# One partition-group sum per tile instead of two, and the scaling and transposes of the next tile moved to the second half of a block

### What does this kernel compute?

```python
def even_layer(h, w_in, conv_w, pool_w, pool_scale, w_out):
    proj = h @ w_in                                  # 1024 -> 3072
    xa, gb, gc, za, xp, zp = jnp.split(
        proj, np.cumsum([A_WIDTH] * 4 + [B_WIDTH]).tolist(), axis=-1)
    ya = short_gated_conv(xa, gb, gc, conv_w) * jax.nn.silu(za)
    yb = multiscale_pool(xp, pool_w, pool_scale) * jax.nn.silu(zp)
    return jnp.concatenate([ya, yb], axis=-1) @ w_out

def odd_layer(h, w_in, ln_g, ln_b, w_s, b_s, w_out):
    proj = h @ w_in                                  # 1024 -> 3072
    u, v, z = jnp.split(proj, 3, axis=-1)
    v = layernorm(v, ln_g, ln_b)
    ...
    sv = jnp.einsum('hts,bnshc->bnthc', ws, vc) + b_s.T[None, None, :, :, None]
    y = u * sv.reshape(Bsz, S, C_WIDTH) * jax.nn.silu(z)
    return y @ w_out

def reference(...):
    for i in range(DEPTH):                           # DEPTH = 2
        h = rmsnorm(x, pre_norm[i])
        ...
        x = x + rmsnorm(m, post_norm[i])
```

### What was edited?

From tile 2 on there is one `ssum` for each tile, over all 16 columns, in place of two over 8 columns. It comes after all four `sq`. VectorE and GpSimd still do their `var` work in two halves of 8 columns, now one directly behind the other. In the even layer `pre` of the first two units moves from behind A 1 to behind A 2 and their `tr` to ahead of B 2; `pre` of the last two units moves from ahead of B 2 to behind it. In the odd layer the order shifts in the same way. The last two `tr` of an even-layer block and `gm` keep their places. The waits on the counts of `ssum` are adapted.

```diff
--- before.py
+++ after.py
@@ -82,18 +82,18 @@
         elif layer_of(k) == 0:
             st += head
             st += [("A", k, 0)] + nxt(("sq", 0), ("sq", 1))
-            st += [("B", k, 0)] + prv(("out", 0)) + nxt(("ssum", 0), ("var", 0)) + prv(("pvar", 0)) + [("conv", k, 0)]
+            st += [("B", k, 0)] + prv(("out", 0), ("pvar", 0)) + [("conv", k, 0)]
             st += prv(("pst", 0)) + mid1
-            st += [("A", k, 1)] + nxt(("pre", 0), ("pre", 1)) + [("conv", k, 1)]
-            st += prv(("out", 1), ("pvar", 1)) + nxt(("sq", 2)) + prv(("pst", 1)) + mid2
+            st += [("A", k, 1)] + nxt(("sq", 2)) + [("conv", k, 1)]
+            st += prv(("out", 1), ("pvar", 1)) + nxt(("sq", 3)) + prv(("pst", 1)) + mid2
             if k == 2:
                 st += [("mask", 2, 0)]
             if k == NT - 1:
                 st += [("wuz", k, h) for h in range(3)]
-            st += [("B", k, 1)] + nxt(("sq", 3), ("tr", 0))
-            st += [("A", k, 2)] + nxt(("ssum", 1), ("var", 1), ("tr", 1))
+            st += [("B", k, 1)] + nxt(("ssum", 0), ("var", 0), ("var", 1))
+            st += [("A", k, 2)] + nxt(("pre", 0), ("pre", 1))
             st += prv(("out", 2), ("pvar", 2)) + [("conv", k, 2)] + [("setup1", 2, 0), ("setup2", 2, 0)] * (k == 2)
-            st += prv(("pst", 2)) + mid3 + nxt(("pre", 2), ("pre", 3)) + [("B", k, 2)]
+            st += prv(("pst", 2)) + mid3 + nxt(("tr", 0), ("tr", 1)) + [("B", k, 2)] + nxt(("pre", 2), ("pre", 3))
             if k == NT - 1:
                 st += [("wuz", k, h) for h in range(3, 6)]
             st += [("A", k, 3)] + nxt(("tr", 2), ("tr", 3), ("gm", 0))
@@ -110,11 +110,11 @@
             st += [("V", k, 3), ("vn", k, 3)] + nxt(("sq", 0)) + [("H", k, 0), ("out", p, 1), ("pvar", p, 1)] + nxt(("sq", 1))
             st += [("S", k, 0), ("yh", k, 0), ("pst", p, 1)] + mid2 + [("wout1", k, 0)]
             st += [("S", k, 1), ("H", k, 1), ("yh", k, 1), ("wout1", k, 1)] + nxt(("sq", 2))
-            st += [("S", k, 2), ("H", k, 2), ("yh", k, 2), ("wout1", k, 2)] + nxt(("ssum", 0), ("var", 0), ("sq", 3))
-            st += [("out", p, 2), ("pvar", p, 2)] + nxt(("pre", 0), ("pre", 1)) + [("pst", p, 2)] + mid3 + [("wout1", k, 3)]
-            st += [("S", k, 3), ("H", k, 3), ("yh", k, 3)] + nxt(("tr", 0), ("ssum", 1), ("var", 1))
-            st += [("S", k, 4), ("H", k, 4), ("yh", k, 4)] + nxt(("tr", 1), ("pre", 2), ("pre", 3))
-            st += [("S", k, 5), ("H", k, 5), ("yh", k, 5)] + nxt(("tr", 2))
+            st += [("S", k, 2), ("H", k, 2), ("yh", k, 2), ("wout1", k, 2)] + nxt(("sq", 3))
+            st += [("out", p, 2), ("pvar", p, 2), ("pst", p, 2)] + mid3 + [("wout1", k, 3)]
+            st += [("S", k, 3), ("H", k, 3), ("yh", k, 3)] + nxt(("ssum", 0), ("var", 0), ("var", 1))
+            st += [("S", k, 4), ("H", k, 4), ("yh", k, 4)] + nxt(("pre", 0), ("pre", 1), ("tr", 0))
+            st += [("S", k, 5), ("H", k, 5), ("yh", k, 5)] + nxt(("pre", 2), ("pre", 3), ("tr", 1), ("tr", 2))
             st += [("out", p, 3), ("pvar", p, 3)] + nxt(("tr", 3), ("gm", 0)) + [("pst", p, 3)]
             st += [("S", k, 6), ("H", k, 6), ("yh", k, 6)]
             st += [("S", k, 7), ("H", k, 7), ("yh", k, 7)]
@@ -123,15 +123,15 @@
             st += [("V", k, 0), ("vn", k, 0)] + nxt(("sq", 0))
             st += [("V", k, 1), ("vn", k, 1)] + nxt(("sq", 1))
             st += [("out", p, 0), ("pvar", p, 0), ("pst", p, 0)] + mid1 + [("V", k, 2), ("vn", k, 2)]
-            st += [("V", k, 3), ("vn", k, 3)] + nxt(("ssum", 0), ("var", 0)) + [("out", p, 1), ("pvar", p, 1)]
-            st += [("H", k, 0), ("pst", p, 1)] + mid2 + [("S", k, 0), ("yh", k, 0)] + nxt(("pre", 0))
-            st += [("S", k, 1), ("H", k, 1), ("yh", k, 1)] + nxt(("pre", 1))
-            st += [("S", k, 2), ("H", k, 2), ("yh", k, 2)] + nxt(("tr", 0), ("sq", 2))
-            st += [("out", p, 2), ("pvar", p, 2)] + nxt(("tr", 1), ("sq", 3)) + [("pst", p, 2)] + mid3
+            st += [("V", k, 3), ("vn", k, 3)] + [("out", p, 1), ("pvar", p, 1)]
+            st += [("H", k, 0), ("pst", p, 1)] + mid2 + [("S", k, 0), ("yh", k, 0)] + nxt(("sq", 2))
+            st += [("S", k, 1), ("H", k, 1), ("yh", k, 1)] + nxt(("sq", 3))
+            st += [("S", k, 2), ("H", k, 2), ("yh", k, 2)] + nxt(("ssum", 0), ("var", 0), ("var", 1))
+            st += [("out", p, 2), ("pvar", p, 2), ("pst", p, 2)] + mid3 + nxt(("pre", 0), ("pre", 1))
             st += [("ldr", k, 2), ("ldr", k, 3)] * last
-            st += [("S", k, 3), ("H", k, 3), ("yh", k, 3)] + nxt(("ssum", 1), ("var", 1))
-            st += [("S", k, 4), ("H", k, 4), ("yh", k, 4)] + nxt(("pre", 2))
-            st += [("S", k, 5), ("H", k, 5), ("yh", k, 5)] + nxt(("pre", 3), ("tr", 2))
+            st += [("S", k, 3), ("H", k, 3), ("yh", k, 3)] + nxt(("tr", 0), ("pre", 2))
+            st += [("S", k, 4), ("H", k, 4), ("yh", k, 4)] + nxt(("tr", 1), ("pre", 3))
+            st += [("S", k, 5), ("H", k, 5), ("yh", k, 5)] + nxt(("tr", 2))
             st += ([("out", p, 3), ("pvar", p, 3)] + nxt(("tr", 3), ("gm", 0)) + [("pst", p, 3)]) * (not last)
             st += [("S", k, 6), ("H", k, 6), ("yh", k, 6)]
             st += [("S", k, 7), ("H", k, 7), ("yh", k, 7)]
@@ -417,7 +417,7 @@
                 elif part == "t":
                     e.wait_ge(d_hT, nHT[q])
                 elif part == "q":
-                    e.wait_ge(d_var, nSum1["var", q[1], q[2]])
+                    e.wait_ge(d_var, nSum1["var", q[1], 1])
                 elif part == "r0":
                     e.wait_ge(s_cterm, 4)
                 elif part == "r1":
@@ -484,9 +484,9 @@
                         chunk(6 * j + (4 if kind == "B" else 0) + i, bank(s, part), hT[par(k)],
                               k if s == ("A", k, 0) and i == 0 else None).then_inc(p_ch, 1)
                 elif kind == "ssum":
-                    e.wait_ge(a_sq, nSq["sq", k, 2 * j + 1])
+                    e.wait_ge(a_sq, nSq["sq", k, 3])
                     bank_free(s, "q")
-                    e.matmul(out=bank(s, "q")[:, 0:8], lhsT=blk, rhs=c_ss(k, 8 * j, 8 * j + 8), start=True,
+                    e.matmul(out=bank(s, "q")[:, 0:16], lhsT=blk, rhs=c_ss(k, 0, 16), start=True,
                              stop=True).then_inc(p_ss, 1)
                 elif kind == "fold":
 
@@ -674,8 +674,8 @@
                 l = layer_of(k)
                 if kind == "var" and k >= NPE:
                     lo, hi = vcols(k, j)
-                    e.wait_ge(p_ss, 2 * (k - NPE) + j + 1)
-                    e.tensor_scalar(out=c_var(k, lo, hi), in0=bank(("ssum", k, j), "q")[:, 0:8], scalar1=EPS,
+                    e.wait_ge(p_ss, k - NPE + 1)
+                    e.tensor_scalar(out=c_var(k, lo, hi), in0=bank(("ssum", k, 0), "q")[:, lo:hi], scalar1=EPS,
                                     scalar2=None, op0=ALU.add).then_inc(d_var, 1)
                 elif kind == "pre" and k < 1:
                     rows = HAL if k < 0 else 128
```

### Where does the old version spend its time?

One profiled execution on the slowest core, in us unless ns is written; L12 is line 12 of the kernel. 1 busy time (PEld: TensorE's weight loads), 2 busy tenths in 40 slices (PEclk: granted clock), 3 DMA queues, 4 the chain that ended last, 5 costly groups with the idle time before them and its releaser, 6 DMA issues.

```text
span 951.4 us, 15962 instructions; the slowest of 8 cores (945.1 to 951.4 us)
## 1 busy us (share of the span) xinstructions
PE 923.7 (97%) x4551; PEld 434.8 (46%) x4641; DVE 590.1 (62%) x993; ACT 426.6 (45%) x1103; POOL 432.2 (45%) x375
## 2 busy tenths in 40 slices
PE   7997999999999999999999999999999999999997
PEld 3443444444444444444444444444444444444443
DVE  3573786986878688687845655455554635555435
ACT  4353436346353544635346353543545455352312
POOL 5440544455344444535537355443635436255342
PEclk8998999999999999999999999999999999999999
DMA  9999233456424342442997634243352333431142
GB/s 175 178 174 228 91 131 108 155 100 197 121 71 132 112 155 67 141 123 74 201 213 152 162 134 117 72 145 89 113 133 71 129 111 100 123 133 45 47 153 111
DMA packets 61734, 121.05 MB, mean 127 GB/s; under 512 B 6592, under 2 KB 35520, under 8 KB 61520
## 3 DMA queue, kind: packets, MB, share of 16 engines
q1 hardware_dynamic: 52736, 103.10, 35.0%
q0 software_dynamic: 8912, 16.91, 12.2%
HBM read 103.34 MB, written 33.55 MB: 144 GB/s over the span
## 4 chain that ended last, share of the span: by engine, by line
PE 88%; DMA 4%; DVE 2%; issue 2%; SPq 1%; POOL 1%; ACT 1%; DVEq 0%; POOLq 0%; ACTq 0%
PE psG L430 52%; PE psO L552 21%; PE psG L512 12%; DMA ring<-x 3%; PE psG L525 2%; DMA Win<-win 1%; PE psG L552 1%; SPq L352 1%; DVE tmpw L761 1%; POOL small L917 0%; PE psG L489 0%; SPq L348 0%; ACT xs L588 0%; DVE hT L695 0%; DVE tmpc L744 0%
## 5 line engine op out<-in xcount | busy, mean ns | idle before, releaser
L430 PE MATMUL psG<-hT,Win 128*128 128x512 bf16 x2502 | 564.1, 379 | 6.9 <-DMA Win<-win 3.5
L430 PEld LDWEIGHTS psG<-hT,Win 128*128 128x128 bf16 x2560 | 247.6, 98 | 290.4 <-issue 6.0
L953 POOL TENSOR_TENSOR ring<-ring,tmpo 128x1024 f32<-128x1024 f32 x60 | 147.9, 2465 | 84.1 <-DVE tmpo L882 84.1
L552 PE MATMUL psO<-Wout,yT 128*128 128x512 bf16 x502 | 117.8, 385 | 7.3 <-DMA Wout<-wout 4.7
L663 ACT ACTIVATE tmpo<-psO 128x1024 f32<-128x1024 f32 x60 | 61.3, 1022 | 131.9 <-PE psO L552 131.8
L512 PE MATMUL psG<-Wv,hT 128*128 128x512 bf16 x502 | 112.3, 379 | 0.7 <-DVE tmpa L814 0.2
L947 POOL TENSOR_TENSOR small<-small 128x1 f32<-128x1 f32 x64 | 42.5, 665 | 141.0 <-DVE small L858 138.1
L552 PE MATMUL psO<-Win,yT 128*128 128x512 bf16 x454 | 104.2, 379 | 0.5
L588 ACT ACTIVATE xs<-ring,small 128x256 bf16<-128x256 f32 x224 | 93.5, 497 | 23.5 <-POOL small L917 23.5
L636 ACT ACTIVATE vbuf<-psG,small 128x512 bf16<-128x512 f32 x64 | 46.3, 774 | 119.2 <-DVE small L799 119.2
L942 POOL TENSOR_TENSOR yT<-tmpa,tmps 128x512 bf16<-128x512 f32 x64 | 80.8, 1272 | 33.0 <-DVE tmps L805 32.5
(11 more groups left out here) (87 smaller groups left out, 787.6 us busy)
## 6 DMA issues: line engine op xcount, KB each, us to landing
ring<-x SPq DMA_DIRECT2D x72, 512.0 KB, 5.8
ring<-x SPq DMA_DIRECT2D x224, 128.0 KB, 3.8
x<-ring SPq DMA_DIRECT2D x32, 512.0 KB, 3.1
out<-ring SPq DMA_DIRECT2D x31, 512.0 KB, 2.9
Win<-win POOLq DMA_DIRECT2D x8, 512.0 KB, 11.4
Win<-winz POOLq DMA_DIRECT2D x8, 512.0 KB, 14.1
Wout<-wout POOLq DMA_DIRECT2D x4, 512.0 KB, 17.9
Wv<-winv POOLq DMA_DIRECT2D x4, 512.0 KB, 15.4
```

Source lines behind the costliest of these rows:

```text
L430: i = e.matmul(out=dst, lhsT=Win[:, slot, dk, :], rhs=rhs[:, dk, :], start=(dk == 0), stop=(dk == 7))
L552: i = e.matmul(out=pso(k, j)[:, eh * 512:(eh + 1) * 512], lhsT=yT[par(k)][:, ck, j * 128:(j + 1) * 128], rhs=Wout[l][:, ck, eh * 512:(eh + ...
L953: e.tensor_tensor(out=x_in[:, :], in0=x_in[:, :], in1=tmpo[n % 2][:, :], op=ALU.add).then_inc(g_add, 1)
```

### How long did it take before?

| | us |
|---|---|
| median of 3 runs | 951.73 (951.6 to 953.73) |
| profiled execution: time / span of its slowest core | 952.95 / 951.4 |
| spans of the 8 cores | 945.1 to 951.4 |
| TensorE busy (share of the span) | 923.7 (97%) |
| VectorE, ScalarE, GpSimd busy | 590.1 (62%), 426.6 (45%), 432.2 (45%) |
| share of TensorE in the chain that ended last | 88% |
| ScalarE squares, 128x256 (line 575) | 224 of 405 ns |
| ScalarE scaling, 128x256 (line 588) | 224 of 497 ns |
| VectorE transposes, 128x1024 (line 695) | 56 of 1231 ns |
| GpSimd small powers, mostly 128x8 (line 917) | 37 of 1427 ns |

### Did it help?

Run time went up by 0.76%.

The changed kernel takes 959.18 us in the median of 4 runs (958.51 to 959.96) against 951.66 us before (950.72 to 953.73, 4 runs). The ratio is 1.0076 with a 95% interval of 1.0063 to 1.0088: 7.5 us slower, where 950.7 us was forecast.

What follows compares the result with a forecast made beforehand. The prediction took TensorE as the bound, busy for 923.7 of 951.4 us. From 951.7 us it took 2.0 for saved sums and added 1.0 for waits: 950.7 us, range 948.7 to 955.5.

Steps and rivals of the forecast that it cites:

- What TensorE saves: TensorE's stream: 14 of 28 group sums go, each occupying 0.14 us, together 2.0 us or 0.2% less.
- The wait is near nothing in a typical block: Next block's first matmul, even layer: TensorE hardly waits for the weighting multiplies; perhaps a microsecond in blocks with backlog.
- the shift behind it: Even-layer block: VectorE's weighting multiplies move from 246.5 to about 249, against the next block's first matmul at 249.95.
- 1 us for all waits together: Whole kernel: TensorE's added waits for later preparations, put at 1 us in all.
- ScalarE's later square: Even-layer block: ScalarE scales two units before the output square that started at 233.0, moving it back nearly 1 us.
- In the odd layer there is room: Odd layer: VectorE's instructions stay the same, only later, and there is room for that; no size given.
- The rival that I named: VectorE's backlog delays multiplies in seven even-layer blocks and at the masks: 7 us more, 958.7 us; slower by over 0.3%: 0.23.

### Why was the prediction wrong?

**The main cause.** The changed kernel is 7.5 us slower mainly because TensorE stops once, in block 3, at the merged group sum of tile 4. The time between the second and third output steps of that block grew by 5.8 us (mean of the 8 cores): 3.5 us idle and 2.3 us of matmuls at half the clock. Three things meet in it.

- (a) The single sum of tile 4 needs the squares of all four units and stands behind B 1, where before the second sum stood behind A 2. On core 0 it may start at 221.21. The second one of the kernel before started at 226.99, in a run that was 1.13 us ahead there, so it would be at 228.1: TensorE now asks 6.9 us earlier. The row of the kernel before:

```profile
226.99 0.28 PE L489 MATMUL psG<-small,cst_sb 128*128 128x8 f32 x2
```

- (b) In block 2 the new order makes ScalarE take an output square later and VectorE idle for it, in a block where VectorE has extra work. The last output unit, and behind its store the row loads of tile 4, come 2.7 us later against TensorE.
- (c) These loads are in flight together with the 2 MB (of bfloat16) load of the weights Wv and land after 14.3 us; with the weights issued later they land after 5.1 us. This is not new, they took 15.1 us in the kernel before; new is that the sum is asked for before they are there.

Each was taken away or put in by itself. With block 3 alone put back (and with it the early sum) the step was 0.0 us and the kernel 0.9998 of before; with the Wv load issued later and nothing else, likewise 0.0 us and 0.9998. With block 2 alone put back (no late row loads) 2.4 us were left, 1.0025 of before. In the old kernel, block 3 alone in the new order made 0.6 us (one trace, no ratio), and blocks 2 and 3 together 6.9 us and 1.0075. So (a) and (c) are needed; (b) makes the greater part of the size. The landing of the rows also differs by about 2 us between runs of the same order, so the sizes with (b) are known less well than the zeros.

**What TensorE saves: right.** The forecast took a saved sum as 0.14 us of the stream, 2.0 us for 14 of them. The differences of the output steps fall by 0.14 us a block wherever nothing waits.

**"The wait is near nothing in a typical block": right, but the shift behind it was overrated.** I let the weighting multiplies move back by 2.5 us, to just before TensorE needs them. In block 4 they moved by 0.6 us against TensorE and stayed 2.8 us ahead: VectorE had idle time in the old order that the moved transposes filled. None of the new waits is for the multiplies.

**The step that failed: 1 us for all waits together.** With the slow matmuls behind the first they came to 8.1 us: 5.8 us at the group sum in block 3, and 2.3 us at the step to the odd layer, told below. I asked of one consumer only, the next block's first matmul, whether a later preparation would still reach it. I did not ask it of the sum itself: what it now waits for, and when that has its input. The trace before had the signs of it. The block from 204.78 us on, whose rows the forecast used for a typical block, was block 3 itself. On that core, the slowest, ScalarE started the squares of the last unit at 223.00, and the sum was now wanted at 218.73 + 3.45 = 222.2. ScalarE could do them earlier in the new order, but only if the rows were there. The load of Wv was issued at 197 us (core 0), the DMA engines were at full share from 205 to 220 us, and on this core ScalarE waited for the rows of the last unit:

```profile
221.28 0.42 ACT L575 ACTIVATE xs<-ring 128x256 bf16<-128x256 f32 x1 [0.29 <-DMA ring<-x]
```

The four squares end about 1.7 us later, near 223.0, and the sum was now wanted at about 220.1. That gives a wait of up to 3 us, an estimate from these rows. It would not have been exact: the other seven cores had no such wait for rows, and with block 3 alone in the new order the rows came earlier and the wait was at most 0.8 us. But it marks the block.

**ScalarE's later square: seen, and its effect followed down the wrong path.** The forecast had ScalarE wait for the power and take the output square nearly 1 us later. In block 4 it is 0.6 us later against TensorE, in block 2 it is 2.5 us. What followed in block 2 was not a late multiply but a late addition, a late store, and row loads queued behind that store, in the one place where the DMA engines were about to be full.

**"In the odd layer there is room": wrong in its first blocks.** TensorE loses 0.8 us in block 8, the first of the odd layer, where its spatial-mixing matmuls wait for an input that ScalarE writes, and 1.5 us at the start of block 9, where its first projection waits for a bank that VectorE frees late. With blocks 7 and 8 put back as well as block 3, both losses are gone and the kernel is 2.2 us faster than with block 3 alone put back. From block 9's second output step on the room is there: nothing is lost.

**The rival that I named had the right time by luck.** 958.7 us, 0.5 us from the measured time, was to come from multiplies 1 us late in each of seven even-layer blocks and 2 us more where the masks are built. The even-layer blocks other than 3, as far as the start of the run lets them be compared, gained 0.14 us each, the one with the masks too; with one of the seven put back, all of the 5.8 us went away.

**The rest.** 5.8 + 0.8 + 1.5 us of waits less 2.0 us for 14 saved sums gives 6.1 us, on the mean of the cores; measured were 7.5 us on the slowest, with an interval of 6.0 to 8.4 us. With the order put back in blocks 3, 7 and 8 the kernel took 0.9975 (0.9965 to 0.9985) of before, 2.4 us less (1.4 to 3.3), where the 11 sums saved there make 1.5 us. So the idea of the change pays what was forecast for it, in the blocks where nothing else is going on.

**Open.** Which of blocks 7 and 8 makes which of the two small waits; and how much of the rows' landing time is the order's doing and how much differs from run to run and chip to chip: with block 2 put back they land 1.4 us later than with block 3 alone changed, though they are issued at the same moment, and two runs with the same order up to there differ by about 2 us.

### What carries over to other kernels?

When two reductions are merged into one, the merged one waits for the last input of both, at whatever place in the order it gets. Look for the block in which that input arrives last, not at the typical block. Ask of each step that moves what stands behind it on its own engine and in the store and load queues, and look up what the DMA engines carry at that time: the blocks with one-time work (masks, a weight load) set the price. In a stream without gaps, one stop costs more than its length: stops of 2.9 to 3.2 us cost 3.3 to 6.4 us here, since the clock halved behind most of them.

### What did the runs show of the hardware that was not expected?

The price of a gap in TensorE's stream is not a function of its length alone. With block 2 put back, a core that was idle for 3.05 us ran on at full speed and lost 3.3 us in all; another core of the same run, idle for 2.37 us, ran at a granted clock of 0.50 behind it and lost 4.2 us. In the changed kernel core 4 was idle for 3.67 us and lost 3.9, core 0 for 3.32 us and lost 6.3.

Eight small row loads (128 KB each) landed after 5.1 us without, and after 14.3 us beside, the weight load on another queue. The two queues were issued within 0.6 us of each other.
